# Who moves the rows and the expert weights in a mixture-of-experts trunk, and in what pieces

## What was changed

SyncE now moves rows and outputs, four sub-blocks (a quad) at a time, with twelve buffers for rows and eight for outputs; each quad waits for the quad before it of its kind. ScalarE issues the weights of an expert as two transfers, gate and up (4 MB) and down (2 MB), after the last silu of the expert whose place they take; no transfer waits for an earlier one. TensorE waits for whole transfers. The new loop runs over the whole quads but the last; one store quad follows it for that one, and one more for what is left over, which with 40 sub-blocks is none of the layer's.

```diff
-GATE_UP = (0, 2, 1, 3)
+QUAD = 4
+LAND = 16 * QUAD
...
-        xg = at(179, "xg", [P, 8, WIDE])
-        yb = at(187, "yb", [P, 8, WIDE])
+        xg = at(179, "xg", [P, 3 * QUAD, WIDE])
+        yb = at(191, "yb", [P, 2 * QUAD, WIDE])
...
-        def landed(ly, e, t):
-
-            return pair_in[e % DEEP][t], 16 * (ly * EXPERTS_IN[e % DEEP] + e // DEEP + 1)
+        def landed(which, ly, e):
+
+            return which[e % DEEP], 16 * (ly * EXPERTS_IN[e % DEEP] + e // DEEP + 1)
+
+        def load(eng, which, ly, e):
+
+            first, pairs = (0, range(0, 4)) if which is gu_in else (8, range(4, 6))
+            first += (DEEP - 1 - e % DEEP) * RING
+            dst = ring[:, first:first + 2 * len(pairs), :].rearrange("p (t c) n -> p t (c n)", c=2)
+            eng.dma_start(dst, a["we"][ly, e, pairs[0]:pairs[-1] + 1].rearrange("t p n -> p t n")).then_inc(which[e % DEEP], 16)
...
-                    def load(e, pairs):
-
-                        for t in pairs:
-                            first = (DEEP - 1 - e % DEEP) * RING + 2 * t
-                            sp.dma_start(ring[:, first:first + 2, :], a["we"][ly, e, t].rearrange("p (c n) -> p c n", c=2)).then_inc(pair_in[e % DEEP][t], 16)
-
                     sp.wait_ge(*due("pv", HEADS))
                     sp.wait_ge(*due("nrm_l", QT + KT + LT))
-                    load(0, GATE_UP)
-                    load(0, (4, 5))
+                    load(sp, gu_in, ly, 0)
+                    load(sp, dn_in, ly, 0)
                     sp.wait_ge(*due("nrm_l", sum(SQ_GROUPS)))
-                    load(1, (4, 5))
+                    load(sp, dn_in, ly, 1)
                     sp.wait_ge(*due("a_lo", N_CHUNK))
                     sp.wait_ge(*due("opd", 2 + TT))
-                    load(1, GATE_UP)
-                    load(2, GATE_UP)
-                    load(2, (4, 5))
+                    load(sp, gu_in, ly, 1)
+                    load(sp, gu_in, ly, 2)
+                    load(sp, dn_in, ly, 2)
+                    sp.wait_ge(*due("lnb", TT))
+                    sp.dma_start(lnbc[:, :, :], a["ln"][ly, 1].partition_broadcast(P)).then_inc(S["ln2_in"], 16)
+
+                    def fetch(v, at_slot):
+
+                        sp.dma_start(xg[:, at_slot, :], lanes(xbuf[v])).then_inc(xg_in, 16)
+
+                    def fetch_quad():
+
+                        sp.wait_ge(S["xcp"], taken)
+                        sp.wait_ge(xg_in, x_goal)
+                        for _ in range(QUAD):
+                            fetch(bass.ds(sp.snap(xrow, min_val=0, max_val=MAX_SUBS + 3), 1), bass.ds(sp.snap(slot, min_val=0, max_val=3 * QUAD - 1), 1))
+                            sp.reg_add(xrow, xrow, 1)
+                            sp.reg_add(slot, slot, 1)
+                        sp.reg_mod(slot, slot, 3 * QUAD)
+                        sp.reg_add(x_goal, x_goal, LAND)
+                        sp.reg_add(taken, taken, QUAD)
+
+                    def store_quad():
+
+                        sp.wait_ge(S["yevd"], gy)
+                        sp.wait_ge(yst, y_goal)
+                        for _ in range(QUAD):
+                            sp.dma_start(lanes(xbuf[bass.ds(sp.snap(yrow, min_val=0, max_val=MAX_SUBS + 3), 1)]), yb[:, bass.ds(sp.snap(yslot, min_val=0, max_val=2 * QUAD - 1), 1), :]).then_inc(yst, 16)
+                            sp.reg_add(yrow, yrow, 1)
+                            sp.reg_add(yslot, yslot, 1)
+                        sp.reg_mod(yslot, yslot, 2 * QUAD)
+                        sp.reg_add(y_goal, y_goal, LAND)
+
+                    sp.wait_ge(*due("nbd", 1))
+                    subs = sp.value_load(nblk[0:1, N_EXP:N_EXP + 1], min_val=N_EXP, max_val=MAX_SUBS)
+                    sp.reg_alu(whole, subs, 2, ALU.logical_shift_right)
+                    sp.reg_add(base, gy, subs)
                     sp.wait_ge(scat, 16 * 2 * TT * (ly + 1))
                     sp.wait_ge(*due("xgd", 3))
-                    for k in range(4, 8):
-                        sp.dma_start(xg[:, k:k + 1, :], lanes(xbuf[k:k + 1])).then_inc(S["first_in"], 16)
-                        if k % 2:
-                            sp.wait_ge(*due("first_in", 16 * (k - 3)))
-                            sp.sem_inc(xg_in, 32)
-                    before = [(DEEP - 1, 4), (DEEP - 1, 5)]
-                    for e in range(DEEP, N_EXP):
-                        for t in GATE_UP + (4, 5):
-                            if t == GATE_UP[0]:
-                                sp.wait_ge(*due("gu_free", e - DEEP + 1))
-                            if t == 4:
-                                sp.wait_ge(*due("dn_free", e - DEEP + 1))
-                            sp.wait_ge(*landed(ly, *before.pop(0)))
-                            load(e, (t,))
-                            before.append((e, t))
-                    if ly < DEPTH - 1:
-                        sp.wait_ge(*due("gu_free", N_EXP - 1))
-                        for n in range(RA):
-                            sp.dma_start(raw(n), a["wm"][ly + 1, n]).then_inc(pre_in[n], 16)
-                    sp.wait_ge(*due("lnb", TT))
-                    sp.dma_start(lnbc[:, :, :], a["ln"][ly, 1].partition_broadcast(P)).then_inc(S["ln2_in"], 16)
+                    for k in range(QUAD, 2 * QUAD):
+                        fetch(slice(k, k + 1), slice(k, k + 1))
+                    sp.reg_add(x_goal, x_goal, 2 * LAND)
+                    sp.reg_add(next_taken, taken, subs)
+                    for r, first in ((slot, 2 * QUAD), (xrow, 2 * QUAD), (yslot, 0), (yrow, 0)):
+                        sp.reg_mov(r, first)
+                    with sp.Fori(1, sp.snap(whole, min_val=N_EXP // QUAD, max_val=MAX_SUBS // QUAD)):
+                        fetch_quad()
+                        sp.reg_add(gy, gy, QUAD)
+                        store_quad()
+                    sp.reg_add(gy, gy, QUAD)
+                    store_quad()
+                    sp.reg_add(gy, base, 0)
+                    store_quad()
+                    sp.wait_ge(yst, y_goal)
+                    sp.sem_inc(S["allst"], 1)
+                    sp.reg_add(taken, next_taken, 0)
...
+                        pe.wait_ge(*landed(gu_in, ly, e))
                         for k in range(DT):
-                            if k % 4 == 0:
-                                pe.wait_ge(*landed(ly, e, k // 4))
-                                pe.wait_ge(*landed(ly, e, 2 + k // 4))
...
+                        pe.wait_ge(*landed(dn_in, ly, e))
                         for t in range(FT):
-                            if t % 2 == 0:
-                                pe.wait_ge(*landed(ly, e, 4 + t // 2))
...
-                            if e:
-                                with pe.If(b < 1):
-                                    freed("gu_free")
...
-                    def fetch():
-
-                        act.wait_ge(xg_in, x_goal)
-                        for _ in range(2):
-                            act.dma_start(xg[:, bass.ds(act.snap(xslot, min_val=0, max_val=7), 1), :], lanes(xbuf[bass.ds(act.snap(xrow, min_val=0, max_val=MAX_SUBS + 6), 1)])).then_inc(xg_in, 16)
-                            act.reg_add(xrow, xrow, 1)
-                            act.reg_add(xslot, xslot, 1)
-                        act.reg_add(x_goal, x_goal, 32)
-                        act.reg_mod(xslot, xslot, 8)
-
-                    def store():
-
-                        act.wait_ge(scat, 16 * 2 * TT * (ly + 1))
-                        act.wait_ge(S["yevd"], gy)
-                        act.wait_ge(yst, y_goal)
-                        for _ in range(2):
-                            act.dma_start(lanes(xbuf[bass.ds(act.snap(yrow, min_val=0, max_val=MAX_SUBS), 1)]), yb[:, bass.ds(act.snap(yslot, min_val=0, max_val=7), 1), :]).then_inc(yst, 16)
-                            act.reg_add(yrow, yrow, 1)
-                            act.reg_add(yslot, yslot, 1)
-                        act.reg_add(y_goal, y_goal, 32)
-                        act.reg_add(gy, gy, 2)
-                        act.reg_mod(yslot, yslot, 8)
-
-                    act.reg_mov(xrow, 8)
-                    act.reg_mov(xslot, 0)
-                    act.reg_mov(yrow, 0)
-                    act.reg_mov(yslot, 0)
-                    act.reg_mov(odd, 0)
-                    act.reg_add(gy, g, 2)
-                    act.reg_add(x_goal, x_goal, 96)
                     act.wait_ge(*due("xrd", 1))
                     nc.scalar.activation(xg[:, 0, :], bank[3][:, 0:WIDE], ACT.Copy).then_inc(S["xgd"], 1)
                     act.reg_add(gt, g, ly)
@@ -935,22 +936,15 @@
                         with act.Fori(0, blocks) as b:
                             act.wait_ge(S["gud"], g)
                             nc.scalar.activation(sg[0:2 * SUB, :], bank[0][2 * SUB:P, 0:WIDE], ACT.Silu).then_inc(S["sgs"], 1)
-                            with act.If(act.snap(odd, min_val=0, max_val=1) < 1):
-                                if e == 0:
```

(89 more changed lines are left out.)

## The computation

```python
def moe_ffn(x2, router_w, router_bias, w_exp_gate, w_exp_up, w_exp_down):   # x2: 512 x 1024
    expert_idx, gates = route(x2, router_w, router_bias)      # two of 16 experts for each token
    # rows are sorted by expert, and each expert's rows padded to whole blocks
    hb = jax.nn.silu(xb @ w_exp_gate[e]) * (xb @ w_exp_up[e]) # 1024 x 512 each
    yb = hb @ w_exp_down[e]                                   # 512 x 1024
    # every token sums its two rows, scaled by their gates

def hybrid_layer(x, ...):                                     # run DEPTH = 2 times
    mix = ...                                                 # recurrent group and attention group
    x = layer_norm(DN_ALPHA * x + mix @ w_out, ln1_g, ln1_b)
    return layer_norm(DN_ALPHA * x + moe_ffn(x, ...), ln2_g, ln2_b)
```

## Where the time went without the edit

| | |
|---|---|
| median of three runs | 1378.42 us |
| profiled execution, its own time | 1377.17 us |
| its span | 1375.4 us |
| mean granted TensorE clock | 0.899 |
| PE / DVE / ACT / POOL busy | 80% / 38% / 22% / 10% |
| q1 (SyncE's queue): moved | 254.64 MB |
| q10 (ScalarE's queue): moved | 20.45 MB in 20592 packets |
| chain that ended last: DMA xg<-xbuf | 31% of the span |
| chain, first layer: last DMA xbuf<-yb | from 649.10 us, 4.01 us |
| chain, second layer: last DMA xbuf<-yb | from 1333.02 us, 4.12 us |
| weight transfers ring<-we_in | 192 of 1 MB, 7.4 us from issue to landing (median) |

### Profiler output for the unedited kernel

One profiled execution on the slowest core, in us unless ns is written; L12 is line 12 of the kernel. 1 busy time (PEld: TensorE's weight loads), 2 busy tenths in 40 slices (PEclk: granted clock), 3 DMA queues, 4 the chain that ended last, 5 costly groups with the idle time before them and its releaser, 6 DMA issues.

```text
span 1375.4 us, 27801 instructions
## 1 busy us (share of the span) xinstructions
PE 1097.4 (80%) x10740; PEld 716.0 (52%) x10740; DVE 518.4 (38%) x1013; ACT 300.0 (22%) x503; POOL 139.9 (10%) x154
## 2 busy tenths in 40 slices
PE   7999989998757868877189999899877678788660
PEld 6876657854423434434077866677544334344330
DVE  5376574831111111111853756758211111111127
ACT  4236553310000000000332465533100000000001
POOL 1200000020000000000711000000200000000017
PEclk9999999999878879989589999999988888989795
DMA  9522126569988988753412220266698988878614
GB/s 367 198 75 74 45 92 242 214 264 308 324 296 311 313 280 312 278 194 131 183 62 92 77 77 31 92 244 269 245 308 308 316 304 296 290 271 302 214 50 172
DMA packets 68966, 293.04 MB, mean 213 GB/s; under 512 B 6288, under 2 KB 27536, under 8 KB 43792
## 3 DMA queue, kind: packets, MB, share of 16 engines
q1 hardware_dynamic: 43680, 254.64, 51.6%
q10 hardware_dynamic: 20592, 20.45, 4.5%
q0 software_dynamic: 4608, 16.78, 3.2%
HBM read 263.54 MB, written 28.31 MB: 212 GB/s over the span
## 4 chain that ended last, share of the span: by engine, by line
DMA 36%; PE 34%; issue 11%; DVE 9%; ACTq 6%; ACT 2%; POOL 1%; POOLq 0%; SPq 0%; DVEq 0%
DMA xg<-xbuf 31%; PE bank L385 7%; PE bank L387 7%; PE bank L386 6%; PE bank L635 6%; ACTq L901 3%; DMA xbuf<-yb 2%; PE bank L646 2%; DVE x L1365 2%; ACTq L913 2%; PE bank L495 1%; DMA xbuf<-x,small 1%; DMA yg<-xbuf,small 1%; PE bank L487 1%; PE bank L486 1%
## 5 line engine op out<-in xcount | busy, mean ns | idle before, releaser
L635 PE MATMUL bank<-ring,xt 128*32 128x256 f32 x5120 | 344.5, 428 | 8.8 <-issue 6.0
L635 PEld LDWEIGHTS bank<-ring,xt 128*32 128x32 f32 x5120 | 186.3, 123 | 141.8 <-issue 64.4
L1327 DVE TENSOR_TENSOR hb<-bank,sg 64x256 f32<-64x256 f32 x80 | 33.3, 417 | 563.6 <-ACT sg L937 563.6
L937 ACT ACTIVATE sg<-bank 64x256 f32<-64x256 f32 x80 | 30.4, 380 | 691.6 <-DMA xg<-xbuf 281.1
L646 PE MATMUL bank<-ring,ht 128*32 128x256 f32 x2560 | 154.7, 382 | 0.7 <-DVE yb L1313 0.7
L684 PE MATMUL bank<-cst,hb 128*128 128x128 f32 x160 | 40.0, 337 | 141.1 <-DVE hb L1327 141.1
L385 PE MATMUL bank<-xt_hi,hi_a 128*128 128x512 f32 x272 | 107.7, 396 | 3.0 <-DVE xt_lo L992 3.0
L386 PE MATMUL bank<-xt_lo,hi_a 128*128 128x512 f32 x272 | 106.4, 391 | 0.0
L387 PE MATMUL bank<-xt_hi,lo_a 128*128 128x512 f32 x272 | 106.4, 391 | 0.0
L646 PEld LDWEIGHTS bank<-ring,ht 128*32 128x32 f32 x2560 | 75.4, 109 | 54.9 <-issue 13.1
L684 PEld LDWEIGHTS bank<-cst,hb 128*128 128x128 f32 x160 | 18.0, 157 | 164.8 <-DVE hb L1327 155.0
(11 more groups left out here) (225 smaller groups left out, 1393.4 us busy)
## 6 DMA issues: line engine op xcount, KB each, us to landing
ring<-we_in SPq DMA_DIRECT2D x192, 1024.0 KB, 7.4
raw_a<-wm_in SPq DMA_DIRECT2D x54, 512.0 KB, 3.6
xbuf<-yb ACTq DMA_DIRECT2D x80, 128.0 KB
xg<-xbuf ACTq DMA_DIRECT2D x76, 128.0 KB
xbuf<-cst SPq DMA_DIRECT2D x14, 512.0 KB, 8.0
raw_a<-wm_in SPq DMA_DIRECT2D x16, 384.0 KB, 3.0
lnbc<-ln_in SPq DMA_DIRECT2D x4, 1024.0 KB, 7.8
x<-x_in SPq DMA_DIRECT2D x4, 512.0 KB, 6.5
```

The source lines that it names most:

```text
L635: m = nc.tensor.matmul(bank[0][j * SUB:(j + 1) * SUB, 0:WIDE], xt[:, k % 2, k // 2, :], chunk(e, 4 * (1 - j // 2) + k // 2)[:, c0:c0 + WID ...
L1327: nc.vector.tensor_tensor(hb[0:2 * SUB, :], bank[0][0:2 * SUB, 0:WIDE], sg[0:2 * SUB, :], ALU.mult).then_inc(S["hbd"], 1)
```

## Expected

It took waits on row transfers, not arithmetic, to bound the expert stage: 340 us would become 300 to 310 us. Less 6 us a layer for the last store, 2 x (32 - 6) = 52 us gave 1326 us, range 1290 to 1362 us.

## On the chip

The kernel now needs 0.81% less time.

With 20 runs of each kernel the changed one takes 1367.51 us (median; 1361.0 to 1374.85) against 1379.14 us (1373.96 to 1386.86): the ratio is 0.9919, with a 95% interval of 0.9902 to 0.9936. That is 11.6 us gained where 52 were forecast. The profiled execution took 1365.98 us, its span is 1364.0 us and its mean granted clock 0.892.

What follows compares the result with a forecast made beforehand.

Steps and rivals of the forecast that it cites:

- In the expert stage TensorE is ready and waits: Expert stage, 320 to 650 us: TensorE waited 69.4 us for the gated product; ScalarE stood 116.8 us fetching, 71.5 us storing.
- The row queue sets a beat: Expert stage: the pair of row transfers, not arithmetic, sets some 20 us per two sub-blocks; the change doubles work per wait.
- With queues never empty, 335 GB/s, 275 us of transfers a layer: Expert stage: 92 MB of weights and rows a layer, 295 us at 312 GB/s, would take 275 us at 335 GB/s.
- A quad of fetches and one of stores should need about 29 us: Row transfers in the expert stage: about 29 us per fetch and store quad, ten a layer, as long as the weights.
- the rival: Expert stage: deep weight transfers crowd out row packets, giving about 1410 us; chance of slower by over 0.5%: 0.07.
- the sum: Whole kernel: 2 x (32 - 6) = 52 us less, from the stage gain minus the last store quad's cost.
- The strongest way to the other side: Expert stage: deep weight transfers slow row quads from 29 to 37 us, about 1410 us; chance slower by over 0.5%: 0.07.
- The last store quad: End of each layer: an empty store quad waits for the one before and adds about 6 us a layer.

## Afterwards

### Why the forecast of 1326 us was too low

The changed kernel takes 1367.51 us instead of 1379.14 us, 11.6 us less, where 52 us less were forecast. **The main cause: the rows still come too slowly beside the weights. The change took away the limit on outstanding weight transfers, and with no limit the weight queue crowds out the row queue: while both have work, 4.2 weight packets of 8 KB move for one row packet of 1 KB, against 1.4 before.** A fetch of four sub-blocks of 32 rows (a quad) goes out every 37.1 us; before, two pairs took 38.0 us. TensorE waits 145.7 us for rows in the two layers, as long as it waited before for the gated product (141.1 us).

- "In the expert stage TensorE is ready and waits, because ScalarE stands for row transfers": right. In the changed kernel ScalarE waits for TensorE alone, from 320 to 650 us.
- "The row queue sets a beat" of some 20 us per two sub-blocks, which twice the work per wait should shorten: the beat was there, 38.0 us for four, and it stayed, 37.1 us. Moving the rows four at a time from ScalarE, with the old limit on the weights, took 1524.55 us, but ScalarE stood for its own issues there, so this doesn't tell what larger groups hide.
- "With queues never empty, 335 GB/s, 275 us of transfers a layer": this premise failed. With both queues at work the rate was higher than I estimated, 386 GB/s from 360 to 384 us (9.27 MB in 24 us). But the queues were not kept full: in quarters of a microsecond, no weight packet ended in 18% and 22% of the expert stages, against 7% and 6% before, and the stages moved 282 and 280 GB/s. A weight transfer needs a free place among three experts' weights, a free place needs a finished expert, and that needs rows.
- "A quad of fetches and one of stores should need about 29 us": the step that failed, measured 37.1 us. The prediction gives no working for the 29 us. Eight transfers of 128 KB are 1.05 MB, so 29 us wants 36 GB/s for the rows; beside the weights they moved at 25 GB/s with the limit (0.61 MB in 24 us) and at 11 GB/s without it (0.27 MB in 24 us). By these rates the 29 us were too few even at the old share (an estimate of 41 us, had the weights never paused), and the lost limit stands in the rival alone, not in the sum. That the limit matters is shown: taking it alone out of the kernel before cost 63.9 us (1443.66 us against 1379.74 us). Cutting the weights into 1 MB transfers without a limit changed nothing (1369.98 us), so the share hangs on what is outstanding, not on the size of a transfer. That the weights are what holds the rows back is shown too: with the weights of 13 experts left out, but for 128 KB a transfer, the same quads went out every 25.4 us, TensorE waited for none of them, and the kernel took 1190.95 us. How much of the missing gain is the lost limit and how much is too short a price of a quad stays open.
- "The strongest way to the other side: deep weight transfers crowd out the row packets, 37 us a quad, 1410 us": the mechanism and its 37 us came true, the time did not. How 1410 us comes from 37 us isn't worked out: ten quads would be 370 us a layer, 30 us over the 340 us of the stage, and with 6 us for the last store some 1450 us in all. But the rows of the first three quads are there or on their way when the stage begins (the first fetches are issued from 299.14 to 327.58 us). And 37 us was no slowing: the beat before was 38.0 us.
- What gained, in an account of TensorE's time that no run took apart: it is 42.3 us less busy in the two stages and stands idle for 7.9 us more. Of gate and up the mean matmul went from 428 to 382 ns, of down from 382 to 413 ns, in sum 33.1 us of it. After a long wait TensorE starts at the lower level of its clock: in the kernel before the granted clock is 0.50 of full speed (1.2 GHz) from 389.5 to 392 us, after 9 us of waiting, and 1.00 (2.4 GHz) from 397.1 us; the 64 gate and up matmuls then take 4.94 us instead of 3.66 us. From 320 to 650 us the granted clock fell to 0.50 twelve times before and five times after the change, as 18 waits became 5. The Trainium skill, "TensorE: Matmul & The Clock Gate", section "What's actually happening", says that the engine rests at the slower level when idle and goes to the faster one under sustained work; the trace agrees, with 0.50 and 1.00 in these two stretches. The forecast had no such term.
- "The last store quad", which holds nothing of the layer, "adds about 6 us a layer": right in kind, too small. From the last down product to the gather takes 11.3 us more in the first layer and 11.0 us more in the second. With the empty quad alone left out it takes 8.0 and 7.5 us less, and the kernel took 1355.13 us, 12.4 us under the changed kernel. The other 3.3 and 3.4 us stand behind a last real store of four sub-blocks instead of two.

The sum of what the traces show: the two stages are 12.4 and 20.9 us shorter (the second window is 22.0 us shorter from a fixed point, of which 1.1 us came from the first layer), 33.3 us; 22.3 us are given back behind them; 11.0 us are left, where the spans differ by 11.4 us (1375.4 and 1364.0 us). The 40 us that the forecast has too much are some 31 us in the stages, where rows still come late (64 forecast, 33.3 gained), and some 10 us of tail (12 forecast, 22.3 measured).

On the sharing, the Trainium skill, "DMA: Bandwidth & Descriptors", section "Queues, rings and completion order", says that each DMA engine takes the queues in turn and drains a whole packet, which is several descriptors, before it goes to the next. If the 8 KB and 1 KB records of this trace are single descriptors, their share hangs on how many of them a packet of either queue holds, and 1.4 as well as 4.2 can stand beside that rule. What inside the engines makes the difference no run here tells. The Trainium skill, "DMA: Bandwidth & Descriptors", section "Specifications", puts the limit of HBM for a core at about 358 GB/s, as half of what two cores share; here one core runs, and 386 GB/s were held for 24 us.

What stays open: whether the limit, kept by an engine that is free to wait, with the rows on another one that is free as well, would bring the 50 us. It was not tried; with ScalarE keeping the limit the kernel took 1482.64 us, because TensorE then waited 116.0 us for the silu from 320 to 650 us.

### What to carry to other kernels

A wait that seems only to hold a bulk stream back may be what leaves room for the small transfers on which the next work hangs: before it goes, ask which queue then has always something outstanding, and count in the trace what each queue moves while both have work. When waits are moved off an engine, the gain is bounded by what the moved work waits for next; find that in the trace first. And a remainder store that is empty for the sizes at hand still costs its issues and its landing if the stage waits for it.

### What the runs showed of the hardware

- Two queues on the same DMA engines do not share evenly. In the stretches read, the weight queue moved 1.3 to 1.6 packets of 8 KB for one of 1 KB of the rows with two 1 MB transfers outstanding, and 4.0 to 4.2 with no limit. Rows came at some 11 GB/s (0.27 MB in 24 us) beside a full weight stream, and at 25 GB/s (0.61 MB in 24 us) beside a limited one.
- An issue can stand. The row fetches of the changed kernel, by line (min, median, max ns of issuing one):

```profile
L358 SPq DMA_DIRECT2D xg<-xbuf x80: 549/660/22557, 299.1 to 1285.4; - x80
```

  In the kernel before ScalarE's took 2.3 us at most, and the same fetches from SyncE 1.3 us at most with the weights of 13 experts left out. By the packets that had moved, the longest one began with four row transfers outstanding in its queue. So whoever issues several small transfers in a row beside a full stream can stand for them, without any wait in the program.
- The DMA engines moved weights and rows together at 386 GB/s for 24 us, more than the 300 to 315 GB/s of the stage before the change had led me to expect.
